# Pooling by two fp32r matmuls on high and low parts in place of one fp32 matmul, in an encoder trunk

### Which function is being tuned?

```python
def pool_mixer(h, w_grp, scale):          # h = rms_norm(x, pool_norm)
    cs = jnp.cumsum(hf, axis=1)
    pos = jnp.arange(1, T + 1, dtype=jnp.float32)[:, None]
    for g, w in enumerate((2, 4, 8, 16)):           # 256 channels each
        sl = slice(g * POOL_GROUP, (g + 1) * POOL_GROUP)
        c = cs[..., sl]
        lower = jnp.pad(c, ((0, 0), (w, 0), (0, 0)))[:, :T]
        mean = (c - lower) / jnp.minimum(pos, float(w))
        d = (mean - hf[..., sl]).astype(h.dtype)
        outs.append(jnp.einsum('btc,cd->btd', d, w_grp[g]))
    return jnp.concatenate(outs, axis=-1) * scale
...
h = h + pool_mixer(rms_norm(h, pool_norm[j]), pool_w[j], pool_scale[j])
h = h + swiglu(rms_norm(h, dense_norm[j]), dense_w_gate[j], dense_w_up[j], dense_w_down[j])
```

### Which lines change?

The normalised tokens are written as a high part (`tok_hi`, ScalarE) and a low part (`tok_lo`, VectorE), each in two halves of 512 channels; the band is copied to fp32r by GpSimd; a chunk takes six fp32r matmuls, and the last two chunks one more of two columns for what the rounding of the wide band left. The square of tile 1 moves from ScalarE to VectorE. Tiles 1 and 2 are loaded by ScalarE's queue, and the router after the pooling's tokens are free.

```diff
+            act.dma_start(tok[:, 1, :], x[0, P - N_META:2 * P - N_META, :]).then_inc(tok_in[1], 16)
+            act.dma_start(tok[0:T - 2 * P, 2, :], x[0, 2 * P - N_META:SEQ, :]).then_inc(tok_in[2], 16)
...
+            def token_hi(h):
+                for a, rows in enumerate((P, P, T - 2 * P)):
+                    nc.scalar.activation(tok_hi[0:rows, a, 512 * h:512 * h + 512], tok[0:rows, a, 512 * h:512 * h + 512],
+                                         ACT.Copy, scale=tss[0:rows, a:a + 1]).then_inc(tok_hi_done, 1)
...
             act.wait_ge(tok_inverse, 1)
-            nc.scalar.activation(tok_n[:, 0, :], tok[:, 0, :], ACT.Copy, scale=tss[:, 0:1]).then_inc(tok_n_act, 1)
+            token_hi(0)
...
+            token_hi(1)
             hi(0)
-            hi(1)
             act.wait_ge(x_dve, 3)
             for c in range(KD):
+                if c == 4:
+                    hi(1)
...
+            def token_lo(h):
+                for a, rows in enumerate((P, P, T - 2 * P)):
+                    at_ = slice(512 * h, 512 * h + 512)
+                    dve.wait_ge(tok_hi_done, 3 * h + a + 1)
+                    nc.vector.scalar_tensor_tensor(out=tok_lo[0:rows, a, at_], in0=tok[0:rows, a, at_],
+                                                   scalar=tss[0:rows, a:a + 1], in1=tok_hi[0:rows, a, at_].bitcast(F32),
+                                                   op0=ALU.mult, op1=ALU.subtract).then_inc(tok_lo_done, 1)
...
+            dve.wait_ge(tok_in[1], 16)
+            nc.vector.scalar_tensor_tensor(out=xn[:, D:2 * D], in0=tok[:, 1, :], scalar=1.0, in1=tok[:, 1, :],
+                                           op0=ALU.mult, op1=ALU.mult, accum_out=tss[:, 1:2]).then_inc(tok1_squared, 1)
...
+                pool.wait_ge(bands, made[0])
+                pool.tensor_copy(band_r[:, i, :], band[:, i, :]).then_inc(band_r_done, 1)
...
-                mm(ps[:, c, 0:NS], tok_n[:, 0, f], band[:, g + (g == len(WINDOWS) - 1), OLD:T], start=True, stop=False)
-                mm(ps[:, c, P - OLD:NS], tok_n[:, 1, f], band[:, g, 0:T - P], start=False, stop=False)
-                mm(ps[:, c, 2 * P - OLD:NS], tok_n[0:R, 2, f], band[0:R, g, 0:R], start=False, stop=True).then_inc(d_ready, 1)
+                if c % 2 == 0:
+                    pe.wait_ge(band_r_done, g + 1 + 2 * wide)
+                for t, part in enumerate((tok_hi, tok_lo)):
+                    mm(ps[:, c, 0:NS], part[:, 0, f], band_r[:, g + wide, OLD:T], start=(t == 0), stop=False)
+                    mm(ps[:, c, P - OLD:NS], part[:, 1, f], band_r[:, g, 0:T - P], start=False, stop=False)
+                    last = mm(ps[:, c, 2 * P - OLD:NS], part[0:R, 2, f], band_r[0:R, g, 0:R], start=False,
+                              stop=(t == 1 and not wide))
+                if wide:
+                    last = mm(ps[:, c, 0:2], tok_hi[:, 0, f], band_rest[:, :], start=False, stop=True)
+                last.then_inc(d_ready, 1)
```

More of the change, by code:

```diff
@@ L111, in build_encoder @@
         tok = place("tok", A_RAW + 5 * GRAN * 4, [P, 3, D], F32)
-        tok_n = place("tok_n", A_AL + 512, [P, 3, D], F32)
+        tok_hi = place("tok_hi", A_AL + 512, [P, 3, D], F32R)
+        tok_lo = place("tok_lo", A_AL + 512 + 3 * D * 4, [P, 3, D], F32R)
         band = place("band", A_AH, [P, len(WINDOWS) + 1, T], F32)
+        band_r = place("band_r", A_AH + 5632, [P, len(WINDOWS) + 1, T], F32R)
+        band_rest = place("band_rest", A_AH + 2 * 5632, [P, 2], F32R)
         hn_hi = place("hn_hi", A_AH, [P, TT, D], F32R)
@@ L183, in build_encoder @@
         tok_inverse = sem("tok_inverse")
-        tok_n_act = sem("tok_n_act")
-        tok_n_dve = sem("tok_n_dve")
+        tok1_squared = sem("tok1_squared")
+        tok_hi_done = sem("tok_hi_done")
+        tok_lo_done = sem("tok_lo_done")
+        band_r_done = sem("band_r_done")
         tok_turned = sem("tok_turned")
@@ L287, in _ @@
             sp.dma_start(tok[N_META:P, 0, :], x[0, 0:P - N_META, :]).then_inc(tok_in[0], 16)
-            sp.dma_start(tok[:, 1, :], x[0, P - N_META:2 * P - N_META, :]).then_inc(tok_in[1], 16)
-            sp.dma_start(tok[0:T - 2 * P, 2, :], x[0, 2 * P - N_META:SEQ, :]).then_inc(tok_in[2], 16)
             def load(g, src, dst_pat, **sizes):
@@ L323, in _ @@
                           conv_kernel[0].rearrange("t (c p) -> (t c) p", p=P)).then_inc(param_in, 16)
-            sp.dma_start(r32[:, :, :], moe_router[0].rearrange("(k p) e -> p k e", p=P)).then_inc(router_in, 16)
             load(0, pool_w[0].rearrange("g (k p) f -> p (g k) f", p=P), "p (a f) -> p a f", f=GW)
@@ L331, in gate_up @@
                         sp.wait_ge(tok_turned, 6)
-                        sp.wait_ge(tok_n_act, 1)
-                        sp.wait_ge(tok_n_dve, 2)
+                        sp.wait_ge(tok_lo_done, 6)
+                        if w is dense_w_gate:
+                            sp.dma_start(r32[:, :, :], moe_router[0].rearrange("(k p) e -> p k e", p=P)).then_inc(router_in, 16)
                     load(g, w[0][:, col].rearrange("(k p) f -> p k f", p=P),
@@ L439, in _ @@
                                           base=0, pattern=[[1, T]], channel_multiplier=-1))
-            pool.wait_ge(bands, made[0])
-            banded(pool.affine_select(out=band[:, wide, OLD:OLD + 1], in_=band[:, wide, OLD:OLD + 1], compare_op=ALU.not_equal,
-                                      fill=1.0 / (OLD + 1) - 1.0, base=OLD, pattern=[[0, 1]], channel_multiplier=-1))
+                if i == wide:
+                    pool.wait_ge(bands, made[0])
+                    banded(pool.affine_select(out=band[:, wide, OLD:OLD + 1], in_=band[:, wide, OLD:OLD + 1],
+                                              compare_op=ALU.not_equal, fill=1.0 / (OLD + 1) - 1.0, base=OLD,
+                                              pattern=[[0, 1]], channel_multiplier=-1))
+                pool.wait_ge(bands, made[0])
+                pool.tensor_copy(band_r[:, i, :], band[:, i, :]).then_inc(band_r_done, 1)
             assert made[0] == N_BANDS
@@ L491, in residual_hi @@
                                          scale=prm[:, gain + c:gain + c + 1]).then_inc(n_hi_done, 1)
+            act.dma_start(tok[:, 1, :], x[0, P - N_META:2 * P - N_META, :]).then_inc(tok_in[1], 16)
+            act.dma_start(tok[0:T - 2 * P, 2, :], x[0, 2 * P - N_META:SEQ, :]).then_inc(tok_in[2], 16)
             act.wait_ge(consts, 8)
             nc.scalar.activation(warm[:, 0:1], eps, ACT.Sqrt)
-            for a, rows in enumerate((P, P, T - 2 * P)):
+            for n, (a, rows) in enumerate(((0, P), (2, T - 2 * P))):
                 act.wait_ge(tok_in[a], 32 if a == 0 else 16)
@@ L499, in _ @@
                                      accum_out=tss[0:rows, a:a + 1]).then_inc(tok_squared, 1)
-                act.wait_ge(tok_squared, a + 1)
-            nc.scalar.activation(tss, tss, ACT.Sqrt, bias=eps, scale=1.0 / D).then_inc(tok_root, 1)
+                act.wait_ge(tok_squared, n + 1)
             act.wait_ge(tok_turned, 1)
             nc.scalar.activation(X[:, 0:4, 0:P], ps[:, 0, :].rearrange("p (k t) -> p k t", k=4), ACT.Copy).then_inc(x_act, 1)
+            act.wait_ge(tok1_squared, 1)
+            nc.scalar.activation(tss, tss, ACT.Sqrt, bias=eps, scale=1.0 / D).then_inc(tok_root, 1)
+            def token_hi(h):
+                for a, rows in enumerate((P, P, T - 2 * P)):
+                    nc.scalar.activation(tok_hi[0:rows, a, 512 * h:512 * h + 512], tok[0:rows, a, 512 * h:512 * h + 512],
+                                         ACT.Copy, scale=tss[0:rows, a:a + 1]).then_inc(tok_hi_done, 1)
             act.wait_ge(tok_inverse, 1)
-            nc.scalar.activation(tok_n[:, 0, :], tok[:, 0, :], ACT.Copy, scale=tss[:, 0:1]).then_inc(tok_n_act, 1)
+            token_hi(0)
             act.wait_ge(tok_turned, 3)
@@ L680, in inverse @@
                 dve.wait_ge(inverse_done, nn)
+            def token_lo(h):
[5 more added lines that the diff above has]
+                                                   op0=ALU.mult, op1=ALU.subtract).then_inc(tok_lo_done, 1)
+            dve.wait_ge(consts, 8)
+            dve.wait_ge(tok_in[1], 16)
+            nc.vector.scalar_tensor_tensor(out=xn[:, D:2 * D], in0=tok[:, 1, :], scalar=1.0, in1=tok[:, 1, :],
+                                           op0=ALU.mult, op1=ALU.mult, accum_out=tss[:, 1:2]).then_inc(tok1_squared, 1)
             dve.wait_ge(tok_turned, 2)
@@ L686, in _ @@
             dve.wait_ge(tok_inverse, 1)
-            nc.vector.tensor_scalar(tok_n[:, 1, :], tok[:, 1, :], tss[:, 1:2], None, ALU.mult).then_inc(tok_n_dve, 1)
-            R = T - 2 * P
-            nc.vector.tensor_scalar(tok_n[0:R, 2, :], tok[0:R, 2, :], tss[0:R, 2:3], None, ALU.mult).then_inc(tok_n_dve, 1)
+            token_lo(0)
             dve.wait_ge(tok_turned, 4)
@@ L693, in _ @@
             nc.vector.tensor_copy(prm[:, :], ps[:, 6, 0:64]).then_inc(x_dve, 1)
+            token_lo(1)
+            dve.wait_ge(bands, N_BANDS)
```

(19 more changed lines are left out.)

### What does the profiler show before the change?

The page is one execution under the profiler, slowest core; times in us unless marked ns, Lnnn a source line. Parts: engine busy times, 40 slices in busy tenths (PEclk is TensorE's granted clock), DMA queues, the critical chain, the costliest instruction groups (busy, mean ns, idle before and its releaser), DMA issues.

```text
span 1426.2 us, 21990 instructions
## 1 busy us (share of the span) xinstructions
PE 1399.9 (98%) x7681; PEld 1206.6 (85%) x7681; DVE 1132.5 (79%) x1204; ACT 929.8 (65%) x1058; POOL 21.2 (1%) x47
## 2 busy tenths in 40 slices
PE   8999999999999999999999999999999999999997
PEld 6899999999988888887888888788878878887885
DVE  3866664487588879888887988888798889879886
ACT  4645444343477767767776777677687767767774
POOL 2100000000000000000000000000000000000000
PEclk9999999999989999999999999999999999999999
DMA  8555554645469998998999899989989998998990
GB/s 269 179 187 181 183 186 177 207 148 181 173 253 352 367 351 316 355 376 327 329 368 357 312 359 364 351 321 364 346 309 356 379 350 317 361 357 308 364 337 29
DMA packets 205176, 417.46 MB, mean 293 GB/s; under 512 B 7556, under 2 KB 53700, under 8 KB 205140
## 3 DMA queue, kind: packets, MB, share of 16 engines
q1 hardware_dynamic: 204996, 416.44, 80.9%
q10 hardware_dynamic: 144, 0.52, 0.1%
HBM read 415.89 MB, written 1.05 MB: 292 GB/s over the span
## 4 chain that ended last, share of the span: by engine, by line
PE 96%; DVE 2%; ACT 1%; issue 1%; DMA 0%; ACTq 0%; SPq 0%; DVEq 0%
PE ps L1173 22%; PE ps L1171 21%; PE ps L1172 21%; PE ps L954 8%; PE ps L956 8%; PE ps L955 8%; PE ps L1144 2%; PE ps L1205 2%; DVE w_lo L666 1%; PE ps L988 1%; PE ps L1162 1%; PE ps L1163 1%; ACT w_hi L475 1%; DMA tok<-x 0%; PE ps L990 0%
## 5 line engine op out<-in xcount | busy, mean ns | idle before, releaser
L666 DVE TENSOR_TENSOR w_lo<-raw,w_hi 128x1024 fp32r<-128x1024 f32 x792 | 917.6, 1219 | 58.4 <-ACT w_hi L475 56.8
L475 ACT ACTIVATE w_hi<-raw 128x1024 fp32r<-128x1024 f32 x792 | 794.4, 1057 | 119.3 <-PE ps L1173 81.5
L1171 PE MATMUL ps<-w_hi,xg_hi 128*128 128x512 f32 x896 | 356.2, 398 | 6.6 <-DVE w_lo L666 6.6
L1173 PE MATMUL ps<-w_hi,xg_lo 128*128 128x512 f32 x896 | 354.9, 396 | 0.0
L1172 PE MATMUL ps<-w_lo,xg_hi 128*128 128x512 f32 x896 | 353.1, 394 | 0.0
L1171 PEld LDWEIGHTS ps<-w_hi,xg_hi 128*128 128x128 f32 x896 | 168.7, 188 | 46.6 <-issue 9.6
L1172 PEld LDWEIGHTS ps<-w_lo,xg_hi 128*128 128x128 f32 x896 | 168.9, 188 | 38.7
L1173 PEld LDWEIGHTS ps<-w_hi,xg_lo 128*128 128x128 f32 x896 | 168.5, 188 | 37.5
L954 PE MATMUL ps<-n_hi,w_hi 128*128 128x258 f32 x656 | 188.0, 287 | 2.6 <-DVE n_lo L673 2.6
L955 PE MATMUL ps<-n_lo,w_hi 128*128 128x258 f32 x656 | 186.4, 284 | 0.0
L956 PE MATMUL ps<-n_hi,w_lo 128*128 128x258 f32 x656 | 186.2, 284 | 0.0
(11 more groups left out here) (163 smaller groups left out, 1019.7 us busy)
## 6 DMA issues: line engine op xcount, KB each, us to landing
raw<-moe_w_gate SPq DMA_DIRECT2D x112, 1024.0 KB, 6.4
raw<-moe_w_up SPq DMA_DIRECT2D x112, 1024.0 KB, 7.2
raw<-moe_w_down SPq DMA_DIRECT2D x112, 1024.0 KB, 7.2
raw<-dense_w_gate SPq DMA_DIRECT2D x14, 1024.0 KB, 4.9
raw<-dense_w_up SPq DMA_DIRECT2D x14, 1024.0 KB, 5.0
raw<-dense_w_down SPq DMA_DIRECT2D x14, 1024.0 KB, 4.9
raw<-conv_w_in SPq DMA_DIRECT2D x12, 1024.0 KB, 5.1
raw<-conv_w_out SPq DMA_DIRECT2D x4, 1024.0 KB, 4.9
```

What stands on the lines that cost most here:

```text
L475: nc.scalar.activation(w_hi[:, q % RING, :], raw_sub(q), ACT.Copy).then_inc(hi_done, 1)
L666: nc.vector.tensor_tensor(w_lo[:, q % RING, :], raw_sub(q), w_hi[:, q % RING, :].bitcast(F32), ALU.subtract).then_inc(lo_done, 1)
L1171: mm(o, tok_hi, wh, start=first, stop=False)
L1173: return mm(o, tok_lo, wh, start=False, stop=last_one)
```

### How long did it take before?

| | before |
|---|---|
| time, median of 3 | 1424.74 us (1424.28 to 1426.85) |
| span of the profiled execution | 1426.2 us |
| TensorE busy | 1399.9 us, 98% |
| VectorE busy | 1132.5 us, 79% |
| ScalarE busy | 929.8 us, 65% |
| GpSimd busy | 21.2 us, 1% |
| chain that ended last | PE 96%, DVE 2%, ACT 1%, issue 1% |

### What was predicted before the run?

TensorE was taken to bound nearly the whole kernel: 6.5 us less pooling plus a 1 us earlier start made 7.5 us; an earlier pace rise, somewhat under half likely, would make it 11 to 12 us. Forecast 1416.0 us, range 1411.5 to 1419.0.

### Did it help?

Change in run time: +0.27%.

The changed kernel took 1429.53 us (median of 11 runs, 1428.06 to 1430.73) against 1424.74 us (11 runs, 1420.99 to 1428.10): ratio 1.0027, 95% interval 1.0015 to 1.0038. It is slower by about 4 us, where a gain of 8.7 us was forecast.

A forecast was written before the change was run, and what follows sets the result against it.

The forecast's parts named there:

- the forecast booked 6.5 us for them: Pooling on TensorE: eight chunks at about 1.30 us, 10.9 us in all against 17.4 us, 6.5 us less.
- TensorE sets the end where the change acts, and time won there reaches the end: Pooling and first projection: TensorE alone on the chain; 7.5 us less, carried to the end since what follows is TensorE-bound.
- the second half of the splits, the band copies and the late router hide behind the chunks: During the pooling chunks: this extra work, with the band copies on GpSimd, hides behind TensorE's chunks.
- 0.217 us for each fp32r matmul of any width, 1.30 us a chunk: Pooling chunks: price read from thirteen 128-column fp32r matmuls, taken for each width; a chunk 1.30 us against 2.18 us.
- The first chunk starts 1 us earlier: Ahead of the pooling: first three low parts end near 10.6 us, 1 us earlier than 11.65 us.
- 17.4 us is what the pooling costs now: Kernel before: eight pooling chunks run without a gap from 11.65 to 29.07 us, 2.18 us a chunk.
- If fp32r pooling brings the rise of the pace forward, the gain is 11 to 12 us: TensorE's pace, rising at 31.95 us before: an earlier rise makes the whole gain 11 to 12 us; somewhat under half.
- The slower side: Extra DVE and ScalarE splits delay n_lo; dense stage runs some 15 us at half pace, about 1428 us; slower 0.02.

### Why was the prediction wrong?

The cause of the measured outcome: the pooling starts about 2 us later than before, and the cheaper matmuls return little of it. The changed kernel with its pooling matmuls alone put back to fp32 (and the low part of the tokens left out of the sum) took 1430.09 us, 0.28% above the kernel before (0.15% to 0.41%), 4 us by the medians and 3 us by the means: that is what the rest of the change costs, the new loads and the splits of the tokens above all. The matmuls in fp32r then brought it from 1430.09 to 1428.58 us on the same chip, 1.5 us by the medians and 0.3 us by the means, where the forecast booked 6.5 us for them. They return so little because of TensorE's clock, which in seven of eight traces is low (the level of 1.2 GHz) for a part or all of the pooling and rises to 2.4 GHz at a moment that differs from run to run. Where it rises behind the pooling, the new matmuls save 1.9 us (15.5 us in place of 17.4 us). With fp32 matmuls it rises inside the pooling in other executions, which made 6.4 us between two traces of the kernel before; with fp32r matmuls no trace shows that.

- "TensorE sets the end where the change acts, and time won there reaches the end": right. With the 16-row matmuls put on 128 rows (which pools the last 16 tokens over other tokens) the projection began 5 us sooner, and the kernel took 1423.36 us, 4 to 6 us less than the changed one. All eight traces say the same: DVE's first update of X moves between 25.4 us and 34.6 us, and the span ends 1392.6 to 1392.7 us after it in four of them and 1393.6 to 1394.1 us after it in the other four, which have one more stretch at the low clock in the dense layer. That the second half of the splits, the band copies and the late router hide behind the chunks is right too: in the trace TensorE has no gap from 13.81 to 29.27 us.
- "0.217 us for each fp32r matmul of any width, 1.30 us a chunk": this is the first step that failed. The price came from a stream in which every weight load has 128 rows. Here every third has 16, and neither its weight load nor the one behind it ran under the matmul before: a chunk took 1.88 us. With 128 rows in every load it took 1.28 us, so the price was right for the stream that it was read from.
- "The first chunk starts 1 us earlier": the second step that failed, by 3.2 us (13.81 us against a forecast 10.6 us). Tile 1 did come earlier, but tile 0, which everything waits for, took 6.0 us to land in place of 3.3 us, since both queues draw on one transfer rate. With only the loads changed (the router's too) and the pooling left in fp32 the kernel was 0.23% slower than before (0.11% to 0.36%). And six splits, each low part behind its high part and each low part 0.73 us and not 0.6 us, put the start 3.1 us behind the inverse roots, not 1.4 us; with the token loads put back on one queue the kernel was still 0.18% slower than before (0.09% to 0.27%).
- "17.4 us is what the pooling costs now": the third. The trace of before that was read is of one of its longer executions, about 1428 us, and the median is 1424.74 us. In a second trace of the same kernel (span 1419.8 us) the clock rose at 18.5 us, its last four fp32 chunks took 1.20 us each, and the projection began at 23.9 us. Against that execution even 1.30 us a chunk at the low clock, from 13.8 us on, would have won nothing: it ends at 24.2 us.
- "If fp32r pooling brings the rise of the pace forward, the gain is 11 to 12 us", held somewhat under half likely: the reverse is what the runs show. In all four traces with fp32r pooling the clock was low from the first chunk or, with the token loads put back, from its second triple on, until the projection had run for 2.9 to 5.6 us, and none of 23 runs of the changed kernel was under 1428.0 us. In four traces with fp32 pooling the clock rose inside or ahead of it three times, and 34 of 81 runs of the kernel before were under 1425 us. The change gave up a rise that came now and then for matmuls cheaper at the low clock.
- The slower side, "1428 us, by splits that hold back n_lo and a pace lost into the dense stage", had about the right size and only part of the mechanism: the splits held back the first chunk and not `n_lo`, and the stretch at the low clock that the kernel before in part escapes was the pooling itself. A low stretch in the dense layer is in two of the four traces with fp32r pooling, but in two of the four with fp32 pooling as well.

Why fp32r pooling never saw the rise isn't settled. The later start isn't the reason: fp32 pooling that began at 14.1 us saw it at 17.7 us. Nor are the 16-row loads the whole of it: on 128 rows the clock rose at 27.2 us, 2.9 us into the projection, and the twelve runs lie within 3.1 us. Nor do the parts add up exactly: by the ratios the loads alone cost 3.3 us, the splits with fp32r pooling 2.6 us, and both together 2.7 to 3.9 us; the intervals reach about 1.5 us to either side. The router's later load wasn't tried by itself.

### What carries over to other kernels?

Look at the spread of the times before pricing a stage from one trace: compare the traced execution with the median, and if TensorE's starts change their spacing in the stage, ask in how many runs they do so earlier. A price for a matmul holds for the stream that it was read from; a short one with few rows can cost more than its neighbours, because weight loads on both sides of it come into the open. And a second queue didn't bring the first tile sooner, but 2.7 us later: give what is waited for first the transfer rate alone.

### What did the runs show of the hardware?

- The time at which TensorE's clock rises differs from run to run of one kernel: 31.95 us in one trace of before, 18.5 us in another, with busy fp32 work from 11 us on in both. In the second trace, and in the second of the changed kernel, it had also been high for the last transposes and fell while TensorE waited for the pooling's tokens or just after. The two moments of the rise make 5 us in the start of the projection and 6.4 us in the span. The Trainium skill, "TensorE: Matmul & The Clock Gate", section "What's actually happening", says that the same kernel shows different numbers of slow matmuls from run to run; the traces agree.
- 17 us of fp32 matmuls at 100% busy (11.65 to 29.07 us), and 15 us of short fp32r ones, went by at the low clock.
- The column PEclk can mislead early in a trace. In the first traces of both kernels it says 1.00 from 10 to 30 us, where 258-column fp32r matmuls at 29 to 31 us start 0.21 us apart, half the later pace; in the second trace of the changed kernel it says 0.50 from 20 to 30 us, with the same spacing behind it. The spacing is what to trust.
- After TensorE's idle stretches behind the projection the clock fell again in four of the eight traces: in the second trace of the changed kernel the dense layer's matmuls started 0.21 us apart from 44.4 to 47.6 us. These four spans are 0.9 to 1.5 us longer, counted from the first update of X, than the other four.
- A weight load of 16 rows between loads of 128 rows began only with its own matmul, and so did the load behind it: three matmuls took 0.94 us, and 0.64 us with 128 rows in every load.
